# Two-block hybrid model on one core: half of the depthwise convolution moves from VectorE to GpSimd

**Trace summary.** How to read it: one execution, slowest core, us unless ns; L and a number is a source line. 1 busy time by engine, 2 the same in 40 slices (tenths; PEclk the granted TensorE clock), 3 DMA queues, 4 the chain that set the end, 5 groups by cost and what they waited for, 6 DMA issues and landing times.

```text
span 2060.8 us, 23900 instructions
## 1 busy us (share of the span) xinstructions
PE 2017.3 (98%) x9546; PEld 1667.0 (81%) x9546; DVE 1584.8 (77%) x1549; ACT 1200.6 (58%) x1075; POOL 141.9 (7%) x172
## 2 busy tenths in 40 slices
PE   9999999999999999999999999999999999999996
PEld 7788888788888787887878888888888888888885
DVE  6887554788555786547779889888888988888897
ACT  5454443454444454433546777777777777777674
POOL 2511000601000101001001000000000000000100
PEclk9999999999999999999999999999999999999998
DMA  7456554425555446454449989898998989899994
GB/s 254 173 182 219 187 188 176 166 100 173 181 184 187 161 163 221 184 184 164 164 161 386 381 335 421 327 422 333 418 396 346 420 329 421 330 417 383 395 408 173
DMA packets 82851, 557.08 MB, mean 270 GB/s; under 512 B 9624, under 2 KB 9784, under 8 KB 19120
## 3 DMA queue, kind: packets, MB, share of 16 engines
q1 hardware_dynamic: 73952, 525.43, 66.1%
q0 software_dynamic: 8784, 30.06, 3.9%
HBM read 540.24 MB, written 15.22 MB: 270 GB/s over the span
## 4 chain that ended last, share of the span: by engine, by line
PE 88%; DVE 7%; DMA 2%; ACT 1%; issue 1%; SPq 0%; DVEq 0%; POOL 0%; ACTq 0%; POOLq 0%
PE bank L2763 14%; PE bank L2765 14%; PE bank L2764 14%; PE bank L2184 13%; PE bank L2186 13%; PE bank L2185 13%; DVE w_lo L1162 3%; PE bank L2258 2%; PE bank L2282 2%; DMA raw<-in_weights 1%; PE bank L2428 1%; ACT w_hi L760 1%; PE bank L2402 1%; PE bank L2644 0%; DVE x_lo L1200 0%
## 5 line engine op out<-in xcount | busy, mean ns | idle before, releaser
L1162 DVE TENSOR_TENSOR w_lo<-raw,w_hi 128x2048 fp32r<-128x2048 f32 x497 | 1131.3, 2314 | 214.4 <-ACT w_hi L760 213.7
L760 ACT ACTIVATE w_hi<-raw 128x2048 fp32r<-128x2048 f32 x497 | 926.7, 1911 | 142.1 <-PE bank L2186 86.9
L2184 PE MATMUL bank<-w_hi,x_hi 128*128 128x512 f32 x944 | 377.5, 400 | 7.0 <-DVE x_lo L1295 3.8
L2186 PE MATMUL bank<-w_lo,x_hi 128*128 128x512 f32 x944 | 369.5, 391 | 0.0
L2185 PE MATMUL bank<-w_hi,x_lo 128*128 128x512 f32 x944 | 368.5, 390 | 0.0
L2763 PE MATMUL bank<-w_hi,xe_hi 128*128 128x512 f32 x896 | 353.5, 395 | 3.5 <-DVE w_lo L1162 3.5
L2765 PE MATMUL bank<-w_lo,xe_hi 128*128 128x512 f32 x896 | 349.4, 390 | 0.0
L2764 PE MATMUL bank<-w_hi,xe_lo 128*128 128x512 f32 x896 | 348.9, 389 | 0.0
L2184 PEld LDWEIGHTS bank<-w_hi,x_hi 128*128 128x128 f32 x944 | 177.9, 188 | 45.4 <-issue 6.3
L2186 PEld LDWEIGHTS bank<-w_lo,x_hi 128*128 128x128 f32 x944 | 177.6, 188 | 38.3
L2185 PEld LDWEIGHTS bank<-w_hi,x_lo 128*128 128x128 f32 x944 | 177.9, 189 | 34.2
(11 more groups left out here) (350 smaller groups left out, 1763.1 us busy)
## 6 DMA issues: line engine op xcount, KB each, us to landing
raw<-in_weights SPq DMA_DIRECT2D x497, 1024.0 KB, 6.9
table<-ws_t POOLq DMA_DIRECT2D x32, 256.0 KB, 3.8
rows_in<-table POOLq DMA_DIRECT2D x7, 512.0 KB, 8.7
table<-rows_out POOLq DMA_DIRECT2D x7, 512.0 KB, 9.2
raw<-in_weights SPq DMA_DIRECT2D x8, 256.0 KB, 6.8
gmax_rows<-peaks POOLq DMA_DIRECT2D x4, 512.0 KB, 5.0
x<-in_x SPq DMA_DIRECT2D x2, 512.0 KB, 6.1
gb<-in_ln_mix_g POOLq DMA_DIRECT2D x2, 512.0 KB, 4.1
```

The source lines that it names most:

```text
L760: act.activation(w_hi[splits.slot(body, step, k)][:, :], raw[slot][:, :], ACT.Copy).then_inc(*me.up(s.hi_made))
L1162: dve.tensor_tensor(w_lo[slot][:, :], raw[slot][:, :], w_hi[high][:, :].bitcast(F32), ALU.subtract)\
L2184: pe.matmul(out, hi[:, place, rows], w_hi[high][:, cols], start=first, stop=False)
L2186: mm = pe.matmul(out, hi[:, place, rows], w_lo[low][:, cols], start=False, stop=last)
```

**Timings so far.**

| | before |
|---|---|
| time, median of 3 runs | 2061.78 us |
| the profiled execution's own time | 2062.58 us |
| its span in the trace | 2060.8 us |
| TensorE / VectorE / ScalarE / GpSimd busy | 98% / 77% / 58% / 7% |
| chain that ended last | TensorE 88%, VectorE 7%, DMA 2%, ScalarE 1% |
| last addition of the mask starts, first / second layer | 77.36 us / 410.94 us |
| silu's operation starts, first / second layer | 112.64 us / 445 to 446 us |
| stretch 90 to 100 us | TensorE busy 10.00 us, VectorE 9.83, ScalarE 6.66 |
| stretch 60 to 70 us | TensorE busy 6.50 us, VectorE 10.00, GpSimd 9.86 |
| stretch 70 to 80 us | TensorE busy 10.00 us, granted clock 0.86 |

**Reference program.**

```python
def centred_depthwise_conv(x, w):
    K, C = w.shape                      # K = 5 taps, C = 1024 channels
    return lax.conv_general_dilated(
        x, w[:, None, :], window_strides=(1,), padding=[(K // 2, K // 2)],
        dimension_numbers=("NWC", "WIO", "NWC"), feature_group_count=C)

def hybrid_layer(x, ...):               # block 1, called for each of 2 layers; 256 tokens, 1024 wide
    proj = rms_norm(x, norm1_g) @ w_in
    mq, mk, mv, mo, mi, mf, aq, ak, av = jnp.split(...)
    qk = jax.nn.silu(centred_depthwise_conv(jnp.concatenate([mq, mk], axis=-1), conv_w))
    mq, mk = qk[..., :M_WIDTH], qk[..., M_WIDTH:]     # 512 channels each
    ...                                 # mLSTM on mq, mk, mv; dilated attention on aq, ak, av (8 heads)
    x = x + jnp.concatenate([y_m, y_a], axis=-1) @ w_out
    u = jax.nn.relu(rms_norm(x, norm2_g) @ w_up)
    return x + (u * u) @ w_down
```

**Patch.** The upper four channel blocks of the convolution (the channels of `mk`) are computed by GpSimd, behind the mask's additions: five multiplications and four additions of 128x1024, each waiting for the one before it, with the product in `art`, whose contents have been transposed by then. VectorE's five calls `taps(1, j)` are gone, and silu waits for both halves. VectorE's `taps(0, j)` stay. In the first layer the clearing of the table comes behind GpSimd's nine operations.

```diff
@@ gpsimd, behind the additions of the mask
                 op.then_inc(*me.up(s.late_added))
+
+                pool.wait_ge(t_full, tbanks.done(0, layer, 11))
+                pool.wait_ge(t_read, tbanks.done(0, layer, 7))
+                far = conv[:, 4:8, :]
+                taps = pc1[:, PC1["conv"] + 4 * CW:PC1["conv"] + 8 * CW].rearrange("p (b j) -> p b j", j=CW)
+                tap = art[:, 0, :].rearrange("p (b t) -> p b t", b=4)
+                for j in range(CW):
+                    w = taps[:, :, j:j + 1].to_broadcast([P, 4, S])
+                    link(pool.tensor_tensor(far if j == 0 else tap, ct[:, 4:8, j:j + S], w, ALU.mult))
+                    if 0 < j < CW - 1:
+                        link(pool.tensor_tensor(far, far, tap, ALU.add))
+                pool.tensor_tensor(far, far, tap, ALU.add).then_inc(*me.up(s.far_conv_made))
                 if layer == 0:
                     pool.memset(ws_t[:, :, :], 0.0).then_inc(s.nothing_set.sem, 1)
@@ scalar
                 act.wait_ge(*me.next(s.conv_made))
+                act.wait_ge(*me.next(s.far_conv_made))
                 act.activation(conv[:, :, :], conv[:, :, :], ACT.Silu).then_inc(*me.up(s.silu_made))
@@ vector, taps
-                    if (half, j) == (1, CW - 1):
+                    if j == CW - 1:
                         op.then_inc(*me.up(s.conv_made))
@@ vector, the order of the attention
                 peak(2)
                 taps(0, 4)
-                taps(1, 0)
                 turned(2)
                 peak(3)
                 low(14)
-                taps(1, 1)
                 dve.wait_ge(*me.at(s.w_exp, 4))
                 normalise(0, 3).then_inc(*me.up(s.normed))
                 turned(3)
                 peak(4)
-                taps(1, 2)
-                taps(1, 3)
                 evict(v[:, 1, :, 0:MD], MH)
 
                 turned(4)
                 peak(5)
-                taps(1, 4)
                 low(15)
```

More of the change, by code:

```diff
@@ L250 @@
     "pads": (1, 0, 0, 0, 0, 0),
-    "pool_step": (3, 0, 0, 0, 0, 0),
+    "pool_step": (11, 0, 0, 0, 0, 0),
     "peaks_stored": (16, 0, 0, 0, 0, 0),
@@ L274 @@
     "gw_low": (1, 2, 0, 0, 0, 0),
-    "dve_step": (47, 114, 0, 0, 0, 8),
+    "dve_step": (42, 114, 0, 0, 0, 8),
     "rs_in": (3, 12, 0, 0, 0, 1),
@@ L282 @@
     "am_made": (1, 0, 0, 0, 0, 0),
+    "far_conv_made": (1, 0, 0, 0, 0, 0),
     "conv_made": (1, 0, 0, 0, 0, 0),
```

**Effect.** The edit cost 1.6% of the run time.

The changed kernel takes 2095.67 us (median of 4 runs, 2095.04 to 2096.13) beside 2061.82 us for the kernel before on the same chip: ratio 1.0161, 95% interval 1.0149 to 1.0173. It is 33.9 us slower. The span of its trace is 2094.3 us, 33.5 more.

What follows compares the result with a forecast made beforehand. The prediction took TensorE and VectorE as dense together from 83 to 112 us of each block 1 layer; 5 to 6 us lost and 0.5 gained per layer, twice, gave +10 us: 2072 us, range 2064 to 2080.

Steps and rivals of the forecast that it cites:

- each burst waits for the GpSimd operation of 2.5 us under way: VectorE's order in block 1: waits of about 2.1 us before tap 1, 1.7 before the next low part, then 0.2, 0.9, 0.9.
- 4 to 5.5 us late: Block 1 attention: VectorE hands heads 0 to 2 to TensorE about 4 to 5.5 us late.
- GpSimd would end near 114 us: Block 1: GpSimd's nine operations from 77.8 us end near 101 us alone, near 114 with VectorE, about when silu wants them.
- 23 us were forecast: GpSimd, block 1: nine operations of 1024 columns take about 23 us, from 1.28 us for one of 512.
- TensorE gains at most 1 to 1.5 us per layer: Block 1, 83 to 112 us: of some 8 us per layer off VectorE, TensorE gains at most 1 to 1.5.
- TensorE, dense behind it, does not make the lateness good: Block 1 attention: TensorE does not recover the late handover of heads 0 to 2; 5 to 6 us per layer lost.

**Why the prediction was wrong.**

The forecast was 2072 us, 2064 to 2080, slower; measured were 2095.67 us. The direction was right, and so was the reason, that VectorE's instructions with two SBUF inputs and GpSimd's operations exclude each other. How often the turn changes between them was wrong, and with it the size: the loss is 34 us, not 10.

The main cause of the measured outcome: a tap of the convolution that stayed on VectorE is four instructions of 0.42 us with two SBUF inputs, and seven of the eight instructions of taps 1 and 2 had to let a GpSimd operation of 1.9 to 2.4 us pass, whole or, for the first, its rest. Tap 1 took 8.25 us and tap 2 7.49 us instead of 1.67, together 12.4 us more, and the tiny multiplication behind the first head's row maximum took 1.02 us instead of 0.17: 13.3 us, which is the lateness of the first head's product on TensorE. Moving only the staying taps 1 to 4 behind most of GpSimd's work brought the time from 2095.7 to 2069.3 us (this order also has 3.3 us less of VectorE's work in front of the first head); cutting GpSimd's operations into quarters, with the same arithmetic, brought it to 2074.6; with GpSimd writing by memsets for about as long and reading nothing, the upper half of the convolution left out, it was 2064.7.

- *The failed step: "each burst waits for the GpSimd operation of 2.5 us under way."* The prediction let a burst of VectorE instructions wait once and then run through: 2.1 us before tap 1. The trace shows the turn changing after every instruction: tap 1 paid for the rest of one operation and for three whole ones, 6.6 us, and tap 2 for three, 5.8 us. With it fell "4 to 5.5 us late" for the first heads: the first was 13.3 late. The prediction rested on a row of two low parts of the weights that took 10.73 us beside GpSimd operations instead of 4.6. A row of two long instructions could not tell what a run of four short ones pays. Taken apart it held a warning: the first took 7.43 us while four GpSimd operations of 1.28 to 1.30 us ran at full speed beside it, which is more than one wait for the operation under way.
- *GpSimd would end near 114 us, having waited for VectorE's bursts.* It ended at 99.7: it waited 1.95 us for one low part, and beside the taps no more than 0.07 us at a time (2.47 instead of 2.40). Its price was put somewhat too high: 23 us were forecast and 21.9 taken, that wait included. The multiplications, 1.90 us each, were cheaper than the 2.5 that twice the 512-column operation gave, and the additions took 2.40.
- *TensorE gains at most 1 to 1.5 us per layer from the 8 us taken off VectorE, 0.5 in the sum.* Right in the layers: with the upper half of the convolution left out and GpSimd nearly idle, the traces show 0.2 us gained in the first layer and 0.5 in the second, from the first head's product on. The whole time gained nothing, 2063.8 us beside 2062.0. TensorE's wait for the first head, 0.76 us, lay before the first removed tap, and later VectorE only came to wait for TensorE.
- *TensorE, dense behind it, does not make the lateness good.* Right: it was 16.0 us late at the second head and 15.65 at the next layer's start.
- *The term that was not in the sum: the clock.* After 6.9 and 4.3 us of idleness TensorE ran at a granted clock of 0.50, and the way from the first head to the second took 7.98 us instead of 5.31, 2.7 us more in the first layer. With filler matmuls ahead of the first head's transposes and its product, which kept the clock at 1.00 there, it was 5.30 again, and the first layer's end came 2.45 us earlier in the trace. The median of the whole, 2094.4 us, is only 1.3 under the changed kernel's, which its interval does not separate.
- *A second missing term: 2.3 us at the very end.* VectorE's idle time before the last layer norm's statistics, where the profile shows nothing that it waits for, grew from 1.54 to 3.82 us. The kernel with the upper half of the convolution left out and GpSimd nearly idle has it too (3.98), so it comes neither from GpSimd's nine operations nor from lateness. There the last gather starts 1.2 us earlier than before and the span ends 1.2 us later. (Of those 1.2 us the removed taps gave little: the first head's product of the second layer was already that much early, behind a TensorE wait near 402 us that was 1.96 us instead of 3.50. The same wait is as short at 69 us of the first layer in the kernel with memsets, before anything in it differs, so it varies between executions.) The timeline row of the changed kernel:

```profile
2082.68 1.29 DVE L1264 BATCH_NORM_STATS2 small<-acc 128x6 f32<-128x512 f32 x2 [3.82 <-issue]
```

It stands behind the branch that skips the loop over the experts. That VectorE's program is 20 or so instructions shorter in each layer and its code therefore lies elsewhere is a possible reason; it was not tried.

The sum, from the traces: 13.3 us of waiting and 2.3 of the clock, net of what was made good behind it, make 15.65 in the first layer, 14.84 in the second, 0.8 between there and the last gather, 2.3 at the end: 33.6, beside spans that differ by 33.5.

**What to carry to other kernels.**

Price two engines that exclude each other by counting instructions, not bursts: in these runs nearly each short instruction of VectorE paid the length of one instruction of GpSimd. So before work moves to GpSimd, look at what VectorE runs beside it, move that away from it or cut GpSimd's operations down to the length of VectorE's; and see that the relieved engine was the one waited for, at the point in time at which it is relieved. An off-path engine at 7% busy is not free room when it shares a port with the engine that the busiest one follows closely.

**What the runs showed of the hardware.**

- Within the convolution's taps the turn changed between VectorE and GpSimd after every instruction, even within a run of instructions without a semaphore between them, on either side: taps of four took 8.25 us beside operations of 128x1024 (1.9 to 2.4 us each) and 2.7 to 3.6 us beside operations of 128x256. One row does not fit and stays open: in the kernel before, of the two low parts at 56 us the one took 7.43 us and the other 3.38, beside GpSimd operations of 1.28 us.
- What GpSimd does beyond writing decides for instructions with two SBUF inputs: beside memsets the taps took 1.67 us and the low parts 2.28, beside operations that read, the taps up to 8.25. The Trainium skill (SBUF — State Buffer, "Who interferes with whom") states that a VectorE instruction with two SBUF inputs contends with a GpSimd instruction that reads SBUF and not with one that only writes it. These runs agree.
- A VectorE multiplication of 128x2 from SBUF to SBUF can wait in both cases: once 1.72 us beside memsets (0.20 and 0.17 at two other places), up to 2.71 beside operations that read, 0.17 alone. Beside the memset the instruction behind it started 0.08 us after it; beside the operation that read, 2.16 us after it. The Trainium skill (SBUF — State Buffer, "Who interferes with whom") says that `tensor_scalar` can run in a mode that takes both ports and then contends with GpSimd. The two waits agree with that; no run shows which mode the instruction was in. They show that a very small instruction can be one that pays.
- TensorE's granted clock went from 1.00 to 0.50 (2.4 to 1.2 GHz) while it was idle from 84.9 us on, and it was still 0.50 at 94 to 96 us while the engine was busy all the time. It stood at 1.00 again at 98 to 100 us, fell to 0.69 at 100 to 102 in the wait that began at 97.6, and was 0.50 at 104 to 106, again with the engine busy all the time.
